# Sliding-attention values computed feature by feature and then transposed, in a one-core decoder step

## The chip, the cores and the metric

The kernel runs on one core of a Trainium2 chip. The metric is the time of one execution in device microseconds, the median of several. A profile of one execution gives every instruction of the engines: TensorE (PE, with its weight loads as PEld), VectorE (DVE), ScalarE (ACT), GpSimd (POOL), and the DMA queues that SyncE and the others issue.

## What is computed

One layer of a hybrid decoder on 512 prompt tokens, 16 meta tokens and 64 sample tokens, 592 in all. After a layer norm the stream goes through one wide projection, whose columns are the queries, keys and values of a sliding-window attention, the queries, keys and values of a gated linear attention, its decays and gates. Cut to what matters here:

```python
z = u @ w_in_l
q, k, v, gq, gk, gv, ga, gr, gate_pre = jnp.split(z, split_points(), axis=-1)
v = v.reshape(lead + (N_KV, HEAD_DIM))                      # 2 x 64 = 128 columns
log_a = jax.nn.log_sigmoid((ga @ w_alpha2_l + b_alpha_l).astype(jnp.float32)) / GLA_TAU
y_attn = swa_prompt(q, k, v, attn_sink[l])                  # windowed attention uses v
```

The two branches are merged, projected, normalised, sent through a mixture of 32 experts (two per token) and normalised again. The values `v` are also an output (the last window).

## The kernel before

Everything is float32. A product is made of three TensorE matmuls per 128 rows of the contraction: both operands are split into a rounded high part and a remainder, and high x high, high x low and low x high are summed in PSUM (`split_product`, L1726 to L1728). The contraction of 1024 has 8 such pieces, so one job is 24 matmuls into one PSUM bank.

A job has one of two shapes. A **feature job** (L1730) loads 128 weight columns as the stationary operand and streams half of the tokens (288, 296, 256 or 320) past it; its result has features on the partitions. A **token job** (L1739) loads a tile of up to 128 tokens of the stream as the stationary operand and streams the weight columns; its result has tokens on the partitions. The 592 tokens are five tiles, four of 128 and one of 80.

The order of the work is written out by hand: `job_order` (L74) lists all jobs in the order in which TensorE makes them, with the engine that drains each (A is ACT, V is DVE). The place in that list gives a job's bank (number modulo 8) and the counts of the semaphores; TensorE waits before a job until the job eight places earlier is drained (`open_bank`). Each engine's program is a straight list of instructions, run in order.

The stretch that matters lies some 60 to 100 us after the start. TensorE makes there, in order: decay jobs for heads 2 and 3 (L1766), keys (`k`, two feature jobs, L1800), values (`v`, five token jobs of 128 columns, L1802), then the queries and keys of the linear attention (`gq`, `gk`, eight feature jobs each). A weight chunk of 256 columns comes by a SyncE DMA into a ring of four slots; ACT writes its high part (`high`, L830), DVE the remainder (`low`, L1172), and TensorE waits for that with `wait_split`. Keys and values share the chunk `kv`; the first `gq` jobs need `gq0`. `weight_chunks` (L152) names for every chunk the job that uses it last, which frees the slot and the place of the high part.

DVE's program in this stretch has these steps: `decay(2)` and `decay(3)` (L1218 to L1226, six instructions each; they wait for the logarithms that ACT makes, L908), `low("gq0")`, the five drains of `v` (L1145, copies out of PSUM), `apply_decay(2)`, `apply_decay(3)` (L1231 to L1236), `low("gq1")`, and then the drains of `gq` (L1266). In code:

```python
            decay(3)
            low("gq0")
            for i in range(TILES):
                r = ROWS_ALL[i]
                drain(("v", i), v[0:r, i, :], bank(("v", i))[0:r, 0:P])
            apply_decay(2)
```

GpSimd waits for the last `v` drain, moves rows of `v` for the attention and stores the new values (L679 to L684); the attention begins at about 153 us.

Of the kernel before, what the change touches and what calls it, by code (L numbers as in the profile page):

```python
# [19 lines left out]
P = 128  # L20
# [66 lines left out]
def job_order():  # L87

    o = []
    def turned(i):  # L90
        return [(("hT", i, 0), "A"), (("hT", i, 1), "V")]

    def queries(jobs):
        return [(("q", t, x), "A") for t, x in jobs]

    o += turned(0) + turned(1) + queries([(0, 0)]) + turned(2) + queries([(1, 0)]) + turned(3) + turned(4)
    o += queries([(2, 0), (3, 0)])
    o += [(("ga", x), "V") for x in range(2)]
    for g in (0, 1):
        o += [(("la", g, x), "A") for x in range(2)]  # L100
    o += queries([(t, 1) for t in range(4)])
    for g in (2, 3):
        o += [(("la", g, x), "A") for x in range(2)]
    o += [(("k", x), "A") for x in range(2)]
    o += [(("v", i), "V") for i in range(TILES)]
    o += [(("gq", g, x), "V") for g in range(GH) for x in range(2)]
    o += [(("gk", g, x), "V") for g in range(GH) for x in range(2)]
    o += [(("gv", 0, i), "V") for i in range(TILES)]
    o += [(("ktok", 0), "V"), (("ktok", 1), "V")]
    o += [(("kbT", x), "A") for x in range(2)]  # L110
    n = len(UNITS)
    for u in range(n + 3):
        if u < n:
            o.append((("s", u), "V"))
        if u < len(BETWEEN):
            o.append((("gv",) + BETWEEN[u], "V"))
        if 0 <= u - 2 < n:
            o.append((("pT", u - 2), "A"))
        if 0 <= u - 3 < n:
            o.append((("o", u - 3), "V"))  # L120
    for g in range(GH):
        o += [(("keT", g, 0), "A"), (("keT", g, 1), "A"), (("att", g), "V")]
        beside = beside_states(g)
        for c in range(-1, NCH):
            o.append((("U", g, c), "V"))
            if c >= NCH - len(beside):
                key = beside[c - NCH + len(beside)]
                o.append((key, "A" if g else "V"))
        o += [(("go", g, i), "A") for i in range(4)]
        o += [(("gso", g), "A")]  # L130
        o += [(("sU", g, x), "V") for x in SU_ORDER]
    o += [(("gr", t, x), "A") for t in (3, 7) for x in range(2)]
    o += [(("yT", i, x), "V") for i in range(TILES) for x in range(2)]
    for y in range(4):
        for n, eng in (("gA", "A"), ("gB", "A"), ("bA", "V"), ("bB", "V")):
            o += [((n, m, x), eng) for m in (2 * y, 2 * y + 1) for x in range(2)]
    o.append((("mix", 0, 0), "V"))
    for i in range(TILES + 1):
        if i + 1 < TILES:
            o.append((("mix", 0, i + 1), "V"))  # L140
        if i >= 2:
            o.append((("rt", i - 2), "V"))
        if i < TILES:
            o.append((("mix", 1, i), "V"))
        if i:
            o += [(("h1T", i - 1, 0), "A"), (("h1T", i - 1, 1), "V" if i == TILES else "A")]
    o.append((("rt", TILES - 1), "V"))
    o += [(("cnt",), "V"), (("pos",), "V"), (("tbl",), "V"), (("tbw",), "V")]
    return o


def weight_chunks():  # L152

    return ([("q0", ("q", 1, 1)), ("ga", ("ga", 1)), ("q1", ("q", 3, 1)), ("kv", ("v", 4)),
             ("gq0", ("gq", 1, 1)), ("gq1", ("gq", 3, 1)), ("gk0", ("gk", 1, 1)), ("gk1", ("gk", 3, 1))]
            + [(f"gv{x}", ("gv", x, 4)) for x in (0, 2, 3, 1)] + [(f"gr{x}", ("gr", x + 4, 1)) for x in range(4)]
            + [(n + str(y), (job, 2 * y + 1, 1)) for y in range(4)
               for n, job in (("gatesA", "gA"), ("gatesB", "gB"), ("brA", "bA"), ("brB", "bB"))])


def layout():

    at = {}
    top = 0
    for n, w in (("const", CONST_W), ("vec", VEC_W), ("lng", D), ("lnb", D), ("wrt", KC * 36), ("small", 256),
                 ("ring", (RING + 2) * SLOT), ("hT", KC * T), ("gq", GH * TQ), ("gk", GH * T), ("gv", TILES * D),
                 ("yaT", 4 * TQ), ("osb", TILES * D), ("R", 11264)):
        at[n] = top
        top += -(-w * 4 // 32) * 32
    at["end"] = top  # L170

    def inside(base, items):
        x = at[base]
        for n, w in items:
            at[n] = x
            x += -(-w * 4 // 32) * 32
        return x

    gla_end = inside("R", [("kem", 2 * 5 * P), ("Sp", 9 * 256), ("s0", 8 * 256), ("kes", 8 * P),
                           ("qz", 576), ("junk", 256)])  # L180


    at["am"] = at["const"] + 4 * CONST["bias"][0]
    assert 2 * 576 <= CONST["bias"][1]
    assert gla_end <= at["R"] + 4 * (11200 - 5 * T)
    at["hlo_r"] = at["R"] + 4 * (11200 - 5 * T)
    at["hlo_ln"] = at["lng"]

    e1 = inside("R", [("qT", 4 * SEQ), ("qs", 4 * NS), ("kT", T), ("v", TILES * P), ("vm", P), ("vn", 8 * P), ("ktok", 2 * P), ("X", 0)])
    assert inside("X", [("dx", 2 * T), ("dt", 2 * T), ("den", 2 * T)]) <= top  # L190
    assert inside("X", [("S", 3 * 512), ("PT", 3 * 512), ("sbk", 8 * P), ("sbv", 8 * P), ("kbT", 8 * P), ("stat", 3 * 16)]) <= top
    assert inside("R", [("sgA", 4 * HQ), ("sgB", 4 * HQ), ("ya_hi", 4 * TQ)]) <= top
    assert inside("R", [("h1", TILES * D), ("h1T", 8 * TQ)]) <= top
    at["gaT"] = at["yaT"]

    inside("yaT", [("rs", 4 * TQ)])

    GU, DN, mid = KC * 512 * 4, 2 * D * 4, at["ring"] + 4 * 4 * SLOT
    for x, n in ((0, 0), (GU, 1), (3 * GU, 2)):
        at[f"wgu{n}"] = mid + x  # L200
    at["wd0"], at["wd1"], at["wd2"] = mid + 2 * GU, mid + 2 * GU + DN, mid + 4 * GU - DN
    at["wgu2"] = mid + 2 * GU + 2 * DN
    at["wd2"] = at["wgu2"] + GU
    assert at["wd2"] + DN <= at["yaT"]
    at["wgu3"], at["wd3"], at["wd4"] = at["ring"], at["ring"] + GU, at["ring"] + GU + DN
    assert at["wd4"] + DN <= mid
    at["wgu4"], at["onepair"] = at["osb"], at["osb"] + GU
    assert at["onepair"] + 4 * 10 * 3 * COLS <= at["R"]
    inside("h1", [("Xg", NX * D), ("Yt", NY * D)])
    at["wgu5"], at["wd5"] = at["h1T"], at["h1T"] + GU  # L210
    assert at["wd5"] + DN <= top
    inside("yaT", [("sil", F), ("act", F), ("aT", F)])
    at["XT"] = at["rowhot"] = at["const"] + 4 * CONST["bias"][0]
    assert at["XT"] % 32 == 0 and at["rowhot"] + 4 * 10 * P <= at["const"] + 4 * CONST["cmask"][0]
    inside("hT", [("y0", TILES * D)])
    inside("osb", [("y1", TILES * D)])
    inside("h1", [("junk2", D)])
    return at


def decoder_kernel(nc, A, O):
# [15 lines left out]
    with ctx:  # L237
# [5 lines left out]
        def sb(name, shape, dt=f32):  # L243

            n = 1
            for x in shape[1:]:
                n *= x
            views.append(name)
            ap = nc.alloc_sbuf_tensor_at(f"{name}_{len(views)}", [P, n], dt, offset=arena_base + AT[name])[:, :]
            if len(shape) == 3:  # L250
                ap = ap.rearrange("p (a b) -> p a b", b=shape[2])
            if len(shape) == 4:
                ap = ap.rearrange("p (a b c) -> p a b c", b=shape[2], c=shape[3])
            return ap
# [37 lines left out]
        qs = sb("qs", [P, NB_S, 4 * T_S])  # L292
        qT, kT, v, vm = sb("qT", [P, 4, SEQ]), sb("kT", [P, T]), sb("v", [P, TILES, P]), sb("vm", [P, P])
        vn, ktok = sb("vn", [P, 8, P]), sb("ktok", [P, 2, P])
        gaT = sb("gaT", [P, T])
        dx, dt_, den = sb("dx", [P, 2, T]), sb("dt", [P, 2, T]), sb("den", [P, 2, T])
        S, PT = sb("S", [P, 3, 512]), sb("PT", [P, 3, 4 * P])
        sbk, sbv, kbT = sb("sbk", [P, 8, P]), sb("sbv", [P, 8, P]), sb("kbT", [P, 8, P])
# [50 lines left out]
        def bank(key):  # L349
            return psum[INDEX[key] % NBANK]  # L350
# [769 lines left out]
        def _(dve):  # L1120
# [47 lines left out]
            def low(n):  # L1168

                dve.wait_ge(w_hi, CHUNKS.index(n) + 1)  # L1170
                src, dst, high = flat(n) if n != "q0" else second_queries()
                dve.tensor_tensor(dst, src, high, ALU.subtract).then_inc(w_split, 1)  # L1172
# [75 lines left out]
            apply_decay(1)  # L1248
            decay(2)
            decay(3)  # L1250
            low("gq0")
            for i in range(TILES):
                r = ROWS_ALL[i]
# [456 lines left out]
        def _(pe):  # L1710
# [86 lines left out]
            wait_split(pe, "kv")  # L1797
            w = parts("kv")
            for x in range(2):
                feature_job(("k", x), w, slice(0, P), x * HA, HA)  # L1800
            for i in range(TILES):
                token_job(("v", i), w, slice(P, 2 * P), i)  # L1802
            for n, wd_ in (("gq", HQ), ("gk", HA)):
                for g in range(GH):
                    if g % 2 == 0:
# [462 lines left out]
```

## Time and profile before

| what | value |
|---|---|
| median of 3 runs (lowest to highest) | 941.45 us (941.17 to 942.42) |
| the profiled execution | 940.79 us |
| its span, first to last instruction | 939.0 us |
| mean granted TensorE clock | 0.953 of full speed |
| PE busy | 823.9 us, 88% of the span |
| DVE, ACT, POOL busy | 408.7, 276.3, 73.9 us |

The profiled execution lasted 1.79 us longer than its span and lies 0.66 us below the median of the three runs. Busy time counts an engine's instructions from start to end; matmuls overlap in their pipeline, so the pace of a row of matmuls is read from their starts, not from their durations. An engine's timeline lists instructions in order of time, with the idle time before one and what ended it in square brackets.

### The profile page before, as it was taken

To read this page: it belongs to the slowest core of one execution; us is meant where nothing else is said; L and a number is where in the kernel's file an instruction comes from. 1 tells how busy PE (TensorE), PEld (TensorE's weight loads), DVE (VectorE), ACT (ScalarE), POOL (GpSimd) and SP (SyncE) were. 2 spreads that over 40 slices of the span, in tenths; PEclk is the share of its full clock that TensorE was granted. 3 is DMA by queue.
4 is the path that set the end of the run, shared out by engine and by line. 5 is a ranking of instruction groups with operands and counts; after the bars stand their busy time and mean duration, and the time that the engine had idled before them with its cause. 6 is when DMAs were issued, how large, how long until landed. Compare 5 with 4: busy or idle time off the path is not lost.

```text
span 939.0 us, 12914 instructions
## 1 busy us (share of the span) xinstructions
PE 823.9 (88%) x5348; PEld 641.1 (68%) x5348; DVE 408.7 (44%) x790; ACT 276.3 (29%) x532; POOL 73.9 (8%) x96
## 2 busy tenths in 40 slices
PE   2899999998999999999999989997999887677840
PEld 2799999876778878899999988877533332222210
DVE  5546634579525555732314156558022212111118
ACT  6476112345324346522222233111211111010113
POOL 1203100000001100000000000001011100101010
PEclk8999999998699999999999999998899999999975
DMA  9341622110114342222222165159999999999936
GB/s 320 103 135 52 224 87 65 46 46 1 45 52 140 99 132 73 90 69 90 68 90 68 46 224 191 45 185 369 365 407 410 414 412 413 415 413 414 414 141 240
DMA packets 75625, 178.74 MB, mean 190 GB/s; under 512 B 8208, under 2 KB 43248, under 8 KB 71328
## 3 DMA queue, kind: packets, MB, share of 16 engines
q1 hardware_dynamic: 64048, 144.47, 41.7%
q0 software_dynamic: 10832, 31.04, 9.4%
q10 hardware_dynamic: 688, 2.43, 0.7%
q8 instruction: 42, 0.69, 0.3%
q14 instruction: 15, 0.12, 0.0%
HBM read 165.34 MB, written 21.36 MB: 199 GB/s over the span
## 4 chain that ended last, share of the span: by engine, by line
PE 64%; SPq 19%; DVE 8%; DMA 3%; ACT 3%; issue 2%; POOL 0%; ACTq 0%; POOLq 0%; DVEq 0%
PE bank L1726 16%; PE bank L1727 15%; PE bank L1728 15%; SPq L580 14%; SPq L588 4%; PE bank L2114 3%; DMA wgu<-in_w_exp_up 2%; PE bank L1936 1%; PE bank L1836 1%; PE bank L1956 1%; PE bank L1965 1%; PE bank L2032 1%; PE bank L2138 1%; PE bank L1949 1%; PE bank L1974 1%
## 5 line engine op out<-in xcount | busy, mean ns | idle before, releaser
L1726 PE MATMUL bank<-hT,ring 128*128 128x288 f32 (+4 forms) x608 | 183.2, 301 | 9.3 <-POOL osb L667 6.7
L1728 PE MATMUL bank<-hT,ring 128*128 128x288 f32 (+4 forms) x608 | 180.8, 297 | 0.0
L2114 PE MATMUL bank<-wgu,XT 128*64 128x512 f32 x512 | 118.6, 610 | 28.9 <-DMA wgu<-in_w_exp_up 27.2
L1726 PEld LDWEIGHTS bank<-hT,ring 128*128 128x128 f32 (+1 forms) x608 | 114.2, 188 | 15.7 <-issue 12.1
L1728 PEld LDWEIGHTS bank<-hT,ring 128*128 128x128 f32 (+1 forms) x608 | 114.4, 188 | 0.6
L2114 PEld LDWEIGHTS bank<-wgu,XT 128*64 128x64 f32 x512 | 38.1, 140 | 106.9 <-issue 81.1
L1172 DVE TENSOR_TENSOR ring<-ring,ring 128x2048 fp32r<-128x2048 f32 (+2 forms) x32 | 66.9, 2091 | 98.3 <-ACT ring L830 98.2
L830 ACT ACTIVATE ring<-ring 128x2048 fp32r<-128x2048 f32 (+2 forms) x32 | 55.1, 1724 | 108.8 <-PE bank L1728 108.8
L2138 PE MATMUL bank<-wd,aT 128*64 128x512 f32 x256 | 58.5, 597 | 14.5 <-issue 12.9
L1727 PE MATMUL bank<-hlo_r,ring 128*128 128x288 f32 x240 | 70.7, 295 | 0.0
L1727 PE MATMUL bank<-osb,ring 128*128 128x296 f32 (+4 forms) x224 | 67.9, 303 | 0.0
L1658 DVE TENSOR_TENSOR act<-bank,sil 128x256 f32<-128x256 f32 x16 | 6.8, 425 | 136.9 <-PE bank L2124 122.7
L1087 ACT ACTIVATE sil<-bank 128x256 f32<-128x256 f32 x16 | 6.2, 384 | 185.8 <-PE bank L2114 185.8
L1726 PE MATMUL bank<-ring,hT 128*128 128x256 f32 (+3 forms) x200 | 57.4, 287 | 0.4 <-ACT hlo_ln L991 0.4
L1727 PE MATMUL bank<-ring,hT 128*128 128x256 f32 (+3 forms) x200 | 56.0, 280 | 0.0
L2138 PEld LDWEIGHTS bank<-wd,aT 128*64 128x64 f32 x256 | 19.2, 136 | 42.3 <-issue 40.7
L1727 PEld LDWEIGHTS bank<-hlo_r,ring 128*128 128x128 f32 x240 | 45.2, 188 | 0.0
L1728 PE MATMUL bank<-ring,osb 128*128 128x256 f32 (+3 forms) x160 | 44.1, 277 | 0.0
L1727 PE MATMUL bank<-hlo_ln,ring 128*128 128x288 f32 x144 | 42.6, 296 | 0.0
L1727 PEld LDWEIGHTS bank<-osb,ring 128*128 128x128 f32 (+1 forms) x224 | 42.1, 188 | 0.6
L1726 PEld LDWEIGHTS bank<-ring,hT 128*128 128x128 f32 (+1 forms) x200 | 36.8, 184 | 5.0 <-issue 3.3
L1728 PE MATMUL bank<-gv,ring 128*128 128x288 f32 x128 | 37.7, 295 | 0.0
(361 smaller groups left out, 1532.3 us busy)
## 6 DMA issues: line engine op xcount, KB each, us to landing
wgu<-in_w_exp_gate SPq DMA_DIRECT2D x64, 512.0 KB, 16.1
wgu<-in_w_exp_up SPq DMA_DIRECT2D x64, 512.0 KB, 16.9
wd<-in_w_exp_down SPq DMA_DIRECT2D x32, 1024.0 KB, 17.6
ring<-in_w_in SPq DMA_DIRECT2D x17, 1024.0 KB, 5.1
ring<-in_w_in SPq DMA_DIRECT2D x8, 512.0 KB, 4.5
s<-in_state_gla POOLq DMA_DIRECT2D x4, 1024.0 KB, 6.1
out<-s POOLq DMA_DIRECT2D x4, 1024.0 KB, 5.1
ring<-in_w_gla_br SPq DMA_DIRECT2D x4, 1024.0 KB, 5.2
```

Of the source, the lines that this page charges most:

```text
L580: sp.dma_start(wgu[n][a][:, half, kcs], src).then_inc((wg_in if part == 0 else wg_in2)[n], 16)
L588: sp.dma_start(wd[n][a][:, :, :], A["w_exp_down"][0][e, :, :].rearrange("e (p k) n -> p (e k) n", p=P))\
L830: act.activation(dst, src, ACT.Copy).then_inc(w_hi, 1)
L1172: dve.tensor_tensor(dst, src, high, ALU.subtract).then_inc(w_split, 1)
L1726: pe.matmul(out, sh, mh, start=first, stop=False)
L1727: pe.matmul(out, sh, ml, start=False, stop=False)
L1728: return pe.matmul(out, sl, mh, start=False, stop=last)
L1836: ins = pe.matmul(bk[:, c:c + 256], q, kT[rows, (a - 1) * P:(a + 1) * P], start=True, stop=True)
L1936: ins = pe.matmul(bk[:, 0:HV], kem[r:r + 64, b, c // 2, :], gv[r:r + 64, c // 2, gcol], start=True, stop=True)
L1949: pe.matmul(bk[:, 0:HV], am[:, b, i * P:i * P + P], gv[:, i, gcol], start=True, stop=False)
L2114: ins = pe.matmul(bk[t, :].rearrange("p (h f) -> p h f", h=2), XT[:, kc, t], wgu[n][a][:, :, kc, :], start=(kc == 0), stop=(kc == KC - 1))
L2138: ins = pe.matmul(psum[5 + half][t, :], aT[:, kc, t], wd[n][a][:, kc, 512 * half:512 * half + 512], start=(kc == 0), stop=(kc == 1))
```

## The change

The values become two feature jobs, `("vf", 0)` and `("vf", 1)`, of 296 tokens each, made like the keys and ahead of them from the same chunk. DVE drains them into a new buffer `vT` (features on the partitions), after `decay(3)` and ahead of `low("gq0")`. TensorE then makes the two key jobs, waits for the second `vT` drain, and turns `vT` with five transposes into the five PSUM banks in which the token jobs left `v` before. The five drains of `v` and all that follows stay as they are. The last use of chunk `kv` is now the second key job. `vT` lies beside `gaT`, in a region that is free at that time. Two more jobs in the list shift all later jobs by two banks.

```diff
     o += queries([(t, 1) for t in range(4)])
     for g in (2, 3):
         o += [(("la", g, x), "A") for x in range(2)]
+    o += [(("vf", x), "V") for x in range(2)]
     o += [(("k", x), "A") for x in range(2)]
     o += [(("v", i), "V") for i in range(TILES)]
...
-    return ([("q0", ("q", 1, 1)), ("ga", ("ga", 1)), ("q1", ("q", 3, 1)), ("kv", ("v", 4)),
+    return ([("q0", ("q", 1, 1)), ("ga", ("ga", 1)), ("q1", ("q", 3, 1)), ("kv", ("k", 1)),
...
-    at["gaT"] = at["yaT"]
+    at["gaT"], at["vT"] = at["yaT"], at["yaT"] + 4 * T
...
             decay(2)
             decay(3)
+            for x in range(2):
+                drain(("vf", x), vT[:, x * HA:x * HA + HA], bank(("vf", x))[:, 0:HA])
             low("gq0")
...
             for x in range(2):
+                feature_job(("vf", x), w, slice(P, 2 * P), x * HA, HA)
+            for x in range(2):
                 feature_job(("k", x), w, slice(0, P), x * HA, HA)
+            wait_job(pe, ("vf", 1))
             for i in range(TILES):
-                token_job(("v", i), w, slice(P, 2 * P), i)
+                r = ROWS_ALL[i]
+                full(pe.transpose(open_bank(("v", i))[0:r, 0:P], vT[:, i * P:i * P + r], ident))
```

On DVE, from the last instructions of `decay(3)` on, the program before reads as follows (`ring` is the weight chunk of `low`, `dx` and `dt` belong to the decays, `bank` is PSUM).

```order
L1218 SCALAR_TENSOR_TENSOR dx_84<-dx_84,dt_85 128x592
L1219 SCALAR_TENSOR_TENSOR dt_85<-const_49,dx_84 128x592
L1226 TENSOR_SCALAR dx_84<-dx_84 128x592
L1172 TENSOR_TENSOR ring_57<-ring_55,ring_57 128x2048
L1145 COPY v_79<-bank 128x128 x4
L1145 COPY v_79<-bank 80x128
```

Of the change, at the same place:

```order
L1219 SCALAR_TENSOR_TENSOR dx_85<-dx_85,dt_86 128x592
L1220 SCALAR_TENSOR_TENSOR dt_86<-const_49,dx_85 128x592
L1227 TENSOR_SCALAR dx_85<-dx_85 128x592
L1146 COPY vT_84<-bank 128x296 x2
L1173 TENSOR_TENSOR ring_57<-ring_55,ring_57 128x2048
L1146 COPY v_79<-bank 128x128 x4
L1146 COPY v_79<-bank 80x128
```

Two copies have come between the last decay and the remainder of `gq0`; the copies of `v` stay behind it.

On TensorE, the first matmul of each job carries the job's waits. From the first key job on, these first matmuls read before (the keys, the five token jobs, the first `gq` job):

```order
L1726 MATMUL bank<-hT_58,ring_57 128x296 [waits act_drained,w_split]
L1726 MATMUL bank<-hT_58,ring_57 128x296 [waits act_drained]
L1726 MATMUL bank<-ring_57,hT_58 128x128 [waits act_drained]
L1726 MATMUL bank<-ring_57,hT_58 80x128 [waits act_drained]
L1726 MATMUL bank<-hT_58,ring_57 128x288 [waits act_drained,w_split]
```

Of the change, the first matmul of the last key job, the transposes and the first `gq` job:

```order
L1729 MATMUL bank<-hT_58,ring_57 128x296 [waits act_drained]
L1809 MATMUL bank<-const_49,vT_84 128x128 [waits act_drained,dve_drained]
L1809 MATMUL bank<-const_49,vT_84 128x128 [waits act_drained] x3
L1809 MATMUL bank<-const_49,vT_84 80x128 [waits dve_drained]
L1729 MATMUL bank<-hT_58,ring_57 128x288 [waits dve_drained,w_split]
```

The five token jobs are gone; in their place stand transposes whose first waits for DVE (`dve_drained`), which the jobs here did not do before.

## Rows read from the trace of the kernel before

**Rows 1.** The page: span, busy time by engine, and the granted clock by slice.
```profile
span 939.0 us, 12914 instructions
PE 823.9 (88%) x5348; PEld 641.1 (68%) x5348; DVE 408.7 (44%) x790; ACT 276.3 (29%) x532; POOL 73.9 (8%) x96
PEclk8999999998699999999999999998899999999975
```
**Rows 2.** The chain that ended last, between 60 and 95 us: shares by engine and line.
```profile
by line: PE bank L1726 32.0%; PE bank L1728 31.3%; PE bank L1727 31.0%; PE bank L1766 6.2%
```
**Rows 3.** PE's timeline: start, us, engine, line, operation, out<-in, stationary, moving.
```profile
66.54 0.40 PE L1726 MATMUL bank<-hT,ring 128*128 128x296 f32 x1
...
73.17 0.22 PE L1726 MATMUL bank<-ring,hT 128*128 128x128 f32 x1
...
83.83 0.23 PE L1726 MATMUL bank<-ring,hT 128*80 128x128 f32 x1
...
85.56 0.34 PE L1726 MATMUL bank<-hT,ring 128*128 128x288 f32 x1
```
**Rows 4.** DVE's timeline, 73 to 93 us.
```profile
75.97 0.78 DVE L1218 SCALAR_TENSOR_TENSOR dx<-dx,dt 128x592 f32<-128x592 f32 x1 [5.47 <-ACT dt L908]
...
82.65 0.47 DVE L1226 TENSOR_SCALAR dx<-dx 128x592 f32<-128x592 f32 x1
83.04 2.29 DVE L1172 TENSOR_TENSOR ring<-ring,ring 128x2048 fp32r<-128x2048 f32 x1
85.24 1.07 DVE L1145 COPY v<-bank 128x128 f32<-128x128 f32 x5
...
88.14 2.28 DVE L1172 TENSOR_TENSOR ring<-ring,ring 128x2048 fp32r<-128x2048 f32 x1
90.35 0.45 DVE L1266 SCALAR_TENSOR_TENSOR gq<-bank,gq 128x288 f32<-128x288 f32 x1
92.19 0.46 DVE L1266 SCALAR_TENSOR_TENSOR gq<-bank,gq 128x288 f32<-128x288 f32 x1 [1.39 <-PE bank L1728]
92.56 1.22 DVE L1241 TENSOR_TENSOR gv<-gv,lng 128x1024 f32<-128x1024 f32 x1
```
**Rows 5.** DVE's timeline at 42 us: a copy of 296 columns out of PSUM.
```profile
42.61 0.45 DVE L1145 COPY gaT<-bank 16x296 f32<-16x296 f32 x1 [5.05 <-PE bank L1728]
```
**Rows 6.** PE's timeline at 151 us: transposes of 128 columns.
```profile
151.38 0.27 PE L1818 MATMUL bank<-const,kT 128*128 128x128 f32 x1
151.49 0.27 PE L1819 MATMUL bank<-const,kT 128*64 128x128 f32 x1
```
**Rows 7.** PE's timeline: starts after long waits.
```profile
21.05 0.55 PE L1726 MATMUL bank<-hT,ring 128*128 128x256 f32 x1 [6.65 <-POOL osb L667]
...
33.40 0.39 PE L1726 MATMUL bank<-hT,ring 128*128 128x256 f32 x1 [2.40 <-DVE ring L1172]
```
**Rows 8.** Stretches: us, busy us of PE, PEld, DVE, ACT, POOL, PEclk, DMA share, GB/s.
```profile
18.10:21.10 3.00, 0.05 (x1) 0.08 (x1) 2.53 (x7) 2.70 (x7) 2.51 (x2) 0.50 0.95 399
21.10:24.90 3.80, 3.80 (x18) 3.80 (x19) 3.66 (x8) 2.05 (x5) 0.00 (x0) 0.50 1.00 399
24.90:28.00 3.10, 3.10 (x29) 3.10 (x29) 2.65 (x7) 2.03 (x6) 0.00 (x0) 1.00 0.74 235
33.40:36.80 3.40, 3.40 (x28) 3.40 (x29) 2.90 (x9) 2.11 (x6) 1.30 (x1) 1.00 0.00 0
222.90:229.70 6.80, 6.75 (x25) 5.01 (x24) 5.47 (x17) 2.49 (x10) 0.00 (x0) 0.50 0.00 0
```
**Rows 9.** PE's timeline: the same matmul at half and at full clock.
```profile
49.06 0.47 PE L1728 MATMUL bank<-hT,ring 128*128 128x320 f32 x1
49.33 0.47 PE L1726 MATMUL bank<-hT,ring 128*128 128x320 f32 x1
...
53.12 0.31 PE L1728 MATMUL bank<-hT,ring 128*128 128x320 f32 x1
53.27 0.31 PE L1726 MATMUL bank<-hT,ring 128*128 128x320 f32 x1
```

More of the change, by code:

```diff
@@ L294, in decoder_kernel @@
         vn, ktok = sb("vn", [P, 8, P]), sb("ktok", [P, 2, P])
-        gaT = sb("gaT", [P, T])
+        gaT, vT = sb("gaT", [P, T]), sb("vT", [P, T])
         dx, dt_, den = sb("dx", [P, 2, T]), sb("dt", [P, 2, T]), sb("den", [P, 2, T])
```

## The prediction

> **What bounds the kernel here.** I read the page first, then the chain that ended last, then the timelines of PE and DVE side by side around the change. The page [rows 1] says only that PE is busy 88% of the span. What counts is the stretch that the change touches: between 60 and 95 us the chain runs on PE alone [rows 2], without a wait. So 1 us less of PE's work there would end the kernel 1 us earlier, as long as nothing else comes to stand in its place. That is the question for the second view, DVE's timeline [rows 4]. DVE is idle for 5.47 us until ACT's logarithm is there at 75.97, and from then on it runs without a gap: `decay(2)` and `decay(3)` to 83.04 (where the next instruction starts), then `low("gq0")` from 83.04 for 2.29 us, to 85.33, then the drains of `v`. PE starts its first `gq` job, which needs `gq0`, at 85.56 [rows 3]. PE and DVE thus come to this point within 0.23 us of each other. The five value jobs are on the chain, but DVE's line beside them is as good as equally long.
>
> **What PE saves.** The five token jobs run from 73.17 to 85.56 [rows 3], 12.39 us: 96 matmuls of a full tile from 73.17 to 83.83, one every 0.111 us, and 24 of the short tile in 1.73 us. In their place come two feature jobs of 296 columns. The two key jobs are the same matmuls and take 73.17 - 66.54 = 6.63 us [rows 3]. Then five transposes, one every 0.11 us (151.38 to 151.49) [rows 6], together 0.55 us. PE's own work falls by 12.39 - 6.63 - 0.55 = **5.2 us**.
>
> **What DVE gets.** Two copies of 128x296 out of PSUM, ahead of `low("gq0")`. One such copy lasts 0.45 us [rows 5]; behind a drain of nearly that width DVE starts its next instruction after 92.56 - 92.19 = 0.37 us [rows 4]. So the two put 0.74 us between `decay(3)` and `low("gq0")`. Their input is early enough: the two `vf` jobs take the place of the key jobs and end at about 73.2. But DVE runs its list in order, and `decay(3)` stands ahead of them; it ends no earlier than before, since the logarithms hang on the decay jobs, which are made before the change begins. The copies start at 83.04, the second ends at 83.04 + 0.37 + 0.45 = 83.86, `low("gq0")` starts at 83.78 and ends at 86.07.
>
> **What PE then waits for.** It is through with the keys at 66.54 + 2 x 6.63 = 79.80. There it stands before the new wait for `("vf", 1)` until 83.9, 4.1 us. The transposes take it to 84.4 (85.0 at half clock), and then it stands before `wait_split` for `gq0`. That ends at 86.07; after the same instruction's end at 33.34 PE went on at 33.40 [rows 7], so 0.06 us later, 86.13. The first `gq` job, with all of PE's work behind it, starts 86.13 - 85.56 = **0.57 us later** than before. All 5.2 us are lost in two waits. Bounds: if the copies took no time of DVE's, PE would start at 85.33 + 0.06 = 85.39, 0.17 us earlier than before; if they stood end to end, 0.90 us, at 86.29, 0.73 us later.
>
> **What costs nothing, and why.** The `v` drains find their banks full at about 84.5, ahead of their turn at 86.0; their 1.07 us [rows 4] are the same work as before. `apply_decay` and `low("gq1")` slide by 0.74 us, from 88.14 to 88.9; PE needs `gq1` only after four `gq` jobs, some 13 us after its start at 86.13, and the cover is about 8 us. ACT drains the keys 6.6 us later and reads nothing from them before the attention at 153 us. GpSimd's moves of `v` wait for the last drain and come under 1 us later, also for the attention. SyncE's queue gets the slot of `kv` free at 79.8 in place of 85.5, for a chunk that is needed far later: nothing. PSUM: the waits of `open_bank` now look at other jobs, all drained before 83.9.
>
> **The clock.** The second cost is that PE's wait is long. From 79.80 to 86.13 it has 0.55 us of work in 6.33 us. In this trace PE stood still for 6.65 us before 21.05 [rows 7]; the granted clock was 0.50 (1.2 GHz) by 18.1 and came back to 1.00 (2.4 GHz) at 24.9, after PE had worked again for 3.85 us [rows 8]. After a wait of 2.40 us the clock stayed at 1.00 [rows 7, 8]. Ours is in two pieces but nearest in sum to the first. At half clock a 320-column matmul starts every 0.27 us, at full clock every 0.15 [rows 9]; so 0.45 of each us at half clock is lost. 3.8 us of `gq` work at half clock lose **1.7 us**. Lower bound 0 (no fall); upper bound 6.8 us at half clock, as at 222.9 to 229.7 [rows 8], which is 3.0 us.
>
> A rule of the Trainium skill stands against the change here: "TensorE: Matmul & The Clock Gate", section "HAM oscillation", says that PE re-throttles over a long gap and that the work behind it starts cold. By the rule the fall is sure and the sum is the one below; by the 2.40 us wait alone it would stay at the 0.57.
>
> **The sum.** 940.79 of the profiled execution + 0.57 + 1.7 = 943.06. That execution lies 0.66 us under the median of the three runs, so on the footing of the median 941.45 + 2.27 = 943.72; I say **943.7 us**. All work after 86 us hangs on PE's progress (the chain shows no other start), so a delay there arrives at the end in full; the expert weights too are fetched when PE's projections free their places.
>
> **The rivals.**
> *The clock holds (0.14).* For it: the wait is broken by the transposes, and 2.40 us did nothing to the clock. Against: 4.1 us without a matmul is well over 2.40. Then only 0.57 is added: 942.0 us, which counts as no change.
> *The half clock lasts longer (0.12).* The transposes and the first `gq` matmuls could fall so that PE is not yet seen as busy, and 222.9 to 229.7 shows 6.8 us at half clock under work. Then 0.57 + 3.0: 945.0 us. A later stretch that has its own falls of the clock could add the same by shifting against them.
> *The gain goes through (0.05): faster.* PE would save its 5.2 us if `vT` and the remainder of `gq0` were both ready when it asks: the copies done by 79.8 and `low("gq0")` by 80.4. The point that decides is the end of `decay(3)`; it would have to move from 83.04 to about 77.4. Against it: `decay(2)` starts at 75.97 on ACT's release and the two take 7.07 us. Then 941.45 - 5.2 = 936.2 us. The same Trainium skill page, section "Back-to-back issue gap", would also cap this prize: it gives the gap of an isolated matmul as its columns over 2.4 GHz plus 2.5 ns, by which 120 matmuls of 128 columns take an estimated 6.7 us, 48 of 296 columns 6.0 and the transposes 0.3, a saving of 0.4 us and a time of 941.1. The rows do not agree with that for 128 columns: 0.111 us each [rows 3].
> *It does nothing (0.03).* The order of instructions shows the two jobs in and five out, so this needs the delay to be absorbed later, and I see no wait behind 86 us that does not hang on PE: 941.5 us.
>
> **How the numbers follow.** The forecast itself gets 0.66. Its own spread comes from the length of the half clock, 1.5 to 5 us of work, 0.7 to 2.3 us lost: 942.7 to 944.3. A measurement of this kernel can tell about 0.2% from no change, that is 1.9 us, or 943.3 us; two thirds of the forecast's cases lie above (0.42), one third below (0.24). Slower by over 0.2%: 0.42 + 0.12 = 0.54. Within 0.2%: 0.24 + 0.14 + 0.03 = 0.41. Faster: 0.05. The range takes in the clock that holds (942.0 less half a us for the spread of the three runs) and the longer half clock (945.0 and as much more): 941.5 to 945.6; left out are the gain and the tails.
>
> **What would show it.** Right: PE's timeline with a wait of about 4.1 us before the first transpose, released by the DVE copy of `vT`, and a second of about 1.7 us before the first `gq` matmul, released by DVE's `low`; the two copies starting where `decay(3)` ends, near 83.0; the first `gq` matmul near 86.1; the granted clock at 0.50 for some us after it, with `gq` matmuls nearly twice as far apart. Wrong: the first transpose right behind the keys at 79.8, or the first `gq` matmul before 85.5 (then the DVE line was not the bound); the clock at 1.00 through 80 to 92 us (then the second term is nothing); or a delay that is there at 100 us and gone at 153.

## The result, and the profile after

| what | before | after |
|---|---|---|
| median (lowest to highest, runs) | 941.45 us (940.58 to 942.42, 5) | 946.42 us (944.58 to 948.49, 5) |
| ratio, 95% interval | | 1.0044 (1.0028 to 1.0059) |
| the profiled execution, its span | 940.79, 939.0 us | 944.58, 942.8 us |
| mean granted clock | 0.953 | 0.957 |

The change made the kernel slower, by 2.6 to 5.5 us on 941.45. Two later measurements of the same program gave 946.07 and 945.21 us. The page of the changed kernel says little of this: PE's busy time fell by 6.1 us from the 823.9 of [rows 1], and the chain is still mostly PE's, though PE's share of it fell from 64% to 58% and DVE's rose from 8% to 11%.

```profile
span 942.8 us, 12783 instructions
PE 817.8 (87%) x5281; PEld 637.3 (68%) x5281; DVE 409.5 (43%) x792; ACT 276.0 (29%) x532; POOL 73.7 (8%) x96
PEclk9998999999699999999999999997899999999985
PE 58%; SPq 19%; DVE 11%; DMA 5%; ACT 4%; issue 2%; POOL 0%; POOLq 0%; ACTq 0%; DVEq 0%
```

The stretch of the change does. First DVE's timeline of the changed kernel (start, us, engine, line, operation), to be laid beside [rows 4]:

```profile
76.43 0.77 DVE L1219 SCALAR_TENSOR_TENSOR dx<-dx,dt 128x592 f32<-128x592 f32 x1 [5.47 <-ACT dt L909]
...
83.11 0.47 DVE L1227 TENSOR_SCALAR dx<-dx 128x592 f32<-128x592 f32 x1
83.49 0.83 DVE L1146 COPY vT<-bank 128x296 f32<-128x296 f32 x2
84.24 2.28 DVE L1173 TENSOR_TENSOR ring<-ring,ring 128x2048 fp32r<-128x2048 f32 x1
86.44 1.07 DVE L1146 COPY v<-bank 128x128 f32<-128x128 f32 x5
```

DVE waits the same 5.47 us for ACT, runs both decays, then the two copies, and starts `low("gq0")` 84.24 - 83.49 = 0.75 us behind the first of them. This execution came to the place 0.45 us later than the one before did: the second pair of decay jobs on PE (those of heads 2 and 3) starts at 64.81 in it and at 64.36 there. Now PE's timeline, beside [rows 3]:

```profile
80.01 0.29 PE L1731 MATMUL bank<-hT,ring 128*128 128x296 f32 x1
84.38 1.33 PE L1809 MATMUL bank<-const,vT 128*128 128x128 f32 x5 [4.08 <-DVE vT L1146]
86.58 0.61 PE L1729 MATMUL bank<-hT,ring 128*128 128x288 f32 x1 [0.87 <-DVE ring L1173]
86.98 0.44 PE L1730 MATMUL bank<-osb,ring 128*128 128x288 f32 x1
87.22 0.44 PE L1731 MATMUL bank<-hT,ring 128*128 128x288 f32 x1
...
90.58 0.31 PE L1730 MATMUL bank<-osb,ring 128*128 128x288 f32 x1
90.73 0.30 PE L1731 MATMUL bank<-hT,ring 128*128 128x288 f32 x1
```

The last matmul of the keys starts at 80.01 and ends at 80.30; from there PE stands 4.08 us before `vT`, and then 0.87 us before `gq0`. The `gq` matmuls that follow start 0.24 us apart (86.98, 87.22) and from 90.6 on 0.13 to 0.15 apart. From the second pair of decay jobs to the first `gq` matmul, PE needs 21.77 us where it needed 21.20: 0.57 us more, so all of the saved work is lost. The stretches of the changed kernel (us; busy us of PE, PEld, DVE, ACT, POOL; granted clock; DMA share; GB/s) give the clock:

```profile
79.80:83.80 4.00, 0.50 (x4) 0.26 (x2) 3.90 (x8) 3.40 (x8) 0.00 (x0) 1.00 0.59 172
84.40:86.60 2.20, 1.33 (x6) 0.89 (x6) 2.20 (x2) 2.20 (x3) 0.00 (x0) 0.50 0.18 59
86.60:90.60 4.00, 4.00 (x17) 4.00 (x18) 4.00 (x16) 0.43 (x1) 2.80 (x5) 0.50 0.02 3
90.60:95.00 4.40, 4.40 (x35) 4.40 (x35) 1.48 (x2) 0.00 (x0) 4.40 (x8) 1.00 0.12 29
385.00:387.00 2.00, 2.00 (x10) 2.00 (x9) 2.00 (x5) 1.86 (x3) 0.00 (x0) 0.50 0.00 0
222.00:262.00 40.00, 35.31 (x271) 26.85 (x272) 28.55 (x103) 14.69 (x44) 0.93 (x1) 0.79 0.09 27
```

At the end of the wait the clock goes to 0.50 (1.2 GHz). The transposes run at that level, and so do 4.0 us of `gq` work. Then it is back at 1.00 (2.4 GHz). That is what the prediction drew. The last two rows are for the section on why: a half-clock stretch at 385 us that the kernel before does not have, and one at 222 to 262 us in which the changed kernel has less half clock than before (0.79 here, 0.70 there).

### The profile page after: what moved, and what is told of

It reads as the page before. It is cut to its first block, busy times and chain, and to the rows that moved or that the text cites. A ratio compares the mean times of both kernels' runs of the same rounds, so it can differ in the third digit from the quotient of the medians.

```text
span 942.8 us, 12783 instructions
## 1 busy us (share of the span) xinstructions
PE 817.8 (87%) x5281; PEld 637.3 (68%) x5281; DVE 409.5 (43%) x792; ACT 276.0 (29%) x532; POOL 73.7 (8%) x96
## 4 chain that ended last, share of the span: by engine, by line
PE 58%; SPq 19%; DVE 11%; DMA 5%; ACT 4%; issue 2%; POOL 0%; POOLq 0%; ACTq 0%; DVEq 0%
PE bank L1729 15%; SPq L581 15%; PE bank L1730 14%; PE bank L1731 14%; SPq L589 4%; PE bank L2121 3%; DMA wgu<-in_w_exp_up 2%; PE bank L1943 1%; DMA ring<-in_w_out 1%; DVE ring L1173 1%; DMA ring<-in_w_q 1%; PE bank L1963 1%; PE bank L1843 1%; PE bank L1972 1%; PE bank L2039 1%
## 5 line engine op out<-in xcount | busy, mean ns | idle before, releaser
L1729 PE MATMUL bank<-hT,ring 128*128 128x288 f32 (+4 forms) x624 | 190.1, 305 | 10.3 <-POOL osb L668 6.8
L1731 PE MATMUL bank<-hT,ring 128*128 128x288 f32 (+4 forms) x624 | 187.5, 300 | 0.0
L2121 PE MATMUL bank<-wgu,XT 128*64 128x512 f32 x512 | 115.4, 596 | 31.3 <-DMA wgu<-in_w_exp_up 29.6
L1729 PEld LDWEIGHTS bank<-hT,ring 128*128 128x128 f32 (+1 forms) x624 | 119.1, 191 | 17.1 <-issue 12.2
L1731 PEld LDWEIGHTS bank<-hT,ring 128*128 128x128 f32 (+1 forms) x624 | 119.1, 191 | 0.6
L1730 PE MATMUL bank<-osb,ring 128*128 128x296 f32 (+4 forms) x240 | 73.6, 307 | 0.0
L1729 PE MATMUL bank<-ring,hT 128*128 128x256 f32 (+1 forms) x160 | 46.7, 292 | 0.4 <-ACT hlo_ln L992 0.4
L1730 PEld LDWEIGHTS bank<-osb,ring 128*128 128x128 f32 (+1 forms) x240 | 46.2, 193 | 0.6
L1730 PE MATMUL bank<-ring,hT 128*128 128x256 f32 (+1 forms) x160 | 45.2, 283 | 0.0
L1731 PE MATMUL bank<-gv,ring 128*128 128x288 f32 x128 | 37.8, 295 | 0.0
L1730 PE MATMUL bank<-gq,ring 128*128 128x288 f32 x128 | 37.7, 295 | 0.0
L1729 PE MATMUL bank<-gv,ring 128*128 128x288 f32 x128 | 37.7, 295 | 0.0
```

What stands on the lines that cost most here:

```text
L1729: pe.matmul(out, sh, mh, start=first, stop=False)
L1730: pe.matmul(out, sh, ml, start=False, stop=False)
L1731: return pe.matmul(out, sl, mh, start=False, stop=last)
L2121: ins = pe.matmul(bk[t, :].rearrange("p (h f) -> p h f", h=2), XT[:, kc, t], wgu[n][a][:, :, kc, :], start=(kc == 0), stop=(kc == KC - 1))
```

## The experiments

Each median stands beside that of the kernel before on the same chip, in the same session. The change ran three times in all (the result, e4, e9); e2 and e6 ran twice (e11 and e10 are their repeats), and e5 repeats the kernel before. One execution of each run was profiled.

| run | kernel | median us (runs) | before, us | ratio (95%) |
|---|---|---|---|---|
| e1 | change, PE's waits filled too far | 951.20 (6) | 941.69 | 1.0095 (1.0078 to 1.0113) |
| e2 | change, copies ahead of the decays | 945.79 (11) | 941.69 | 1.0044 (1.0030 to 1.0058) |
| e3 | e2 and the split of `gq0` early | 935.57 (6) | 941.69 | 0.9936 (0.9916 to 0.9955) |
| e4 | the change again | 946.07 (12) | 941.69 | 1.0035 (1.0022 to 1.0047) |
| e5 | before again | 941.62 (12) | 942.44 | 0.9997 (0.9984 to 1.0011) |
| e6 | change, waits filled | 942.68 (12) | 942.44 | 0.9997 (0.9985 to 1.0010) |
| e7 | before, PE 2.2 us later | 942.66 (12) | 942.44 | 1.0009 (0.9997 to 1.0022) |
| e8 | before, banks shifted by two | 945.48 (7) | 942.44 | 1.0036 (1.0023 to 1.0048) |
| e9 | the change, a third time | 945.21 (11) | 942.26 | 1.0031 (1.0020 to 1.0042) |
| e10 | e6 again | 941.30 (11) | 942.26 | 0.9988 (0.9976 to 1.0001) |
| e11 | e2 again | 944.76 (11) | 942.26 | 1.0021 (1.0007 to 1.0035) |
| e12 | before, the split of `gq0` early | 942.07 (12) | 942.26 | 0.9993 (0.9978 to 1.0007) |

### The change and the kernel before, measured again (e4, e9, e5)

The programs are the changed kernel (e4, e9) and the kernel before (e5), with no edit.

> The changed kernel once more, for a second profile and five more times. If the place where later falls of the clock happen is a matter of the run, the stretch from 60 to 100 us loses the same 2.3 us again and the later stretches differ from the first profile by up to 1.5 us each, either way. If the shifted order brings a steady loss of its own later, it is found at the same place in both profiles.

> The kernel before, unchanged, for a second profile. The five profiles of kernels with the two added jobs all take 220.0 to 220.8 us from the first transpose of the output of the linear attention (374.8 us in the kernel before) to the first transpose behind the output projection (592.7 us), the one profile of the kernel before takes 217.9. If that is a matter of the run (where the clock falls, how long a weight transfer takes), the second profile lies near 219 to 220.5 us; if the change makes it, at 217.9 again.

> The changed kernel a third time, on one chip with the filled kernel, so that the two can be compared directly. Theory A (0.57 us of late start and a half clock behind the wait): 2 to 2.5 us over the kernel before and 1.5 us or more over the filled kernel. Theory D (the change loses another 1.5 us or more in later stages, whatever the clock does near 86 us): 3.5 us or more over the kernel before, and the filled kernel 1.5 to 2 us over it too.

The loss stands in three sessions, on two chips at least, and by the ratios it is some 3 to 4 us. The piece from the second decay pair to the first `gq` matmul lasts 21.76 us in both repeats of the change and 21.20 in the repeat of before, so the 0.57 us are no chance of one profile.

### Filling PE's waits (e1, e6, e10): is it the clock?

Matmuls of the identity with itself, written into banks that the next job overwrites, keep PE at work while it waits. DVE's line stays as it is in the change.

```diff
+            fill(open_bank(("v", 0)), 18)
             wait_job(pe, ("vf", 1))
...
                 full(pe.transpose(open_bank(("v", i))[0:r, 0:P], vT[:, i * P:i * P + r], ident))
+            fill(open_bank(("gq", 0, 0)), 7)
```

In e1 the numbers were 36 and 14.

> The changed kernel, with TensorE kept busy in its two waits: 36 matmuls of the identity by itself behind the keys, into the bank of the first transpose, and 14 behind the transposes, into the bank of the first gq job. Their results are overwritten. Theory A (a wait on DVE of 0.57 us, and a half clock behind the idle time, which makes the rest): the first gq job starts as late as in the changed kernel, no fall of the clock between 80 and 95 us, and the time is 941.45 + 0.57 = 942.0 us, some 1.7 us or more under the changed kernel. Theory B (what is beyond 0.57 us comes from elsewhere, from the shifted banks or from transfers that are met later): the time stays at 945 to 946 us although the clock holds.

e1 was mis-sized: one such product shows as two matmuls of 0.112 us, so that 36 of them, meant for the 4.1 us of the wait, took 8.2 us, and the transposes started at 88.93. Its 951.2 us tell only that work laid there does not vanish.

> As the first filling run, but 18 and 7 matmuls of the identity in place of 36 and 14: in float32 each shows as two matmuls of 0.112 us, so that 36 overfilled the wait with 8.2 us. 18 fill 4.0 of the 4.1 us, 7 fill 1.6 us. Theory A: the clock stays at 1.00 from 80 to 95 us, the first gq job starts 0.5 to 0.7 us later than in the kernel before, and the time is 0.6 us over the kernel before plus whatever the changed kernel loses after 374 us, 942.0 to 943.5 us. Theory C (the clock has no part in it, the late start is all): as the changed kernel, 945.5 us or more.

> The filled kernel (18 and 7 matmuls of the identity in the two waits) again, beside the changed kernel. Theory A: 0.2 to 0.6 us over the kernel before. Theory D: 1.5 to 2 us over it.

With half as many, PE's timeline in e10 reads:

```profile
82.10 4.18 PE L1808 MATMUL bank<-const 128*128 128x128 f32 x36
86.33 0.77 PE L1814 MATMUL bank<-const,vT 128*128 128x128 f32 x5
86.93 1.73 PE L1808 MATMUL bank<-const 128*128 128x128 f32 x14
88.53 0.40 PE L1729 MATMUL bank<-hT,ring 128*128 128x288 f32 x1
88.77 0.29 PE L1730 MATMUL bank<-osb,ring 128*128 128x288 f32 x1
```

Two stretches of e10 (columns as above):

```profile
82.50:86.70 4.20, 4.15 (x37) 3.96 (x37) 4.10 (x9) 4.11 (x10) 0.00 (x0) 1.00 0.80 246
88.50:92.30 3.80, 3.80 (x30) 3.78 (x29) 3.80 (x16) 0.49 (x1) 2.55 (x4) 1.00 0.03 8
```

The same two of e9, the change on the same chip, whose first `gq` matmul comes at 88.90:

```profile
82.50:86.70 4.20, 0.13 (x1) 0.00 (x0) 4.10 (x9) 3.94 (x9) 0.00 (x0) 0.87 0.71 216
88.50:92.30 3.80, 3.40 (x14) 3.40 (x15) 3.80 (x17) 0.86 (x1) 2.17 (x3) 0.50 0.01 2
```

In 88.5 to 92.3 e10 has 30 matmuls at 1.00; e9 has 14 in its 3.4 us of work at 0.50. The first `gq` matmul is equally late in both against the kernel before (21.76 us from the second decay pair). Yet e10 takes 941.30 us and e9 945.21 beside it: 3.9 us less, for useless work in the place of a wait. So the late start by itself costs nothing that can be measured. The half clock behind the wait accounts for 1.6 of the 3.9 us: by so much the two profiles differ up to 151 us. The rest arises behind 375 us, where the two profiles differ by about 3 us (table in the next section), and e11 below loses nearly as much there with the clock at 1.00 near 86 us; so it is not shown that the whole loss hangs on this half clock. (In e6's profile the first `gq` matmul came 1.72 us late, 22.92 us from the second decay pair: a half-clock stretch at 68.2 to 71.6 us had slowed the jobs ahead of it.)

### Delaying PE without idling it (e7)

```diff
                 token_job(("v", i), w, slice(P, 2 * P), i)
+            bk = open_bank(("gq", 0, 0))
+            for _ in range(10):
+                pe.matmul(bk[:, 0:P], ident, ident, start=True, stop=True)
```

> The kernel before with 10 matmuls of the identity ahead of the first gq job, 2.25 us of work of TensorE at full clock, and nothing else changed. It delays all that follows as much as the changed kernel's two terms together (2.27 us), without a wait, a fall of the clock or other banks. If a delay there arrives at the end in full and no more: 941.45 + 2.25 = 943.7 us. If a shift of the later stages by such an amount brings further losses (as the changed kernel's 4 to 5 us suggest): 945 us or more.

The first `gq` matmul came 2.20 us later (23.40 in place of 21.20) with the clock at 1.00, and the kernel is 0.2 us slower in the median. The interval of the ratio reaches from 0.3 us faster to 2.1 us slower, so a delay that arrives in full, 2.2 us, lies only just outside it. At this place a delay of PE thus did not arrive at the end in full, against what the prediction said. Where it went stands in the next section.

### Moving the copies (e2, e11), the split of `gq0` (e12), and both (e3)

The copies into DVE's idle time, ahead of the decays (e2, e11):

```diff
+            for x in range(2):
+                drain(("vf", x), vT[:, x * HA:x * HA + HA], bank(("vf", x))[:, 0:HA])
             decay(2)
             decay(3)
-            for x in range(2):
-                drain(("vf", x), vT[:, x * HA:x * HA + HA], bank(("vf", x))[:, 0:HA])
             low("gq0")
```

> The changed kernel with the two copies of vT moved ahead of the two decays on DVE, where DVE was idle. Theory A: the transposes follow the keys at once, near 79.8 us, and TensorE waits for the remainder of gq0 only, which is ready at 85.33 us as in the kernel before; its first gq job starts 0.1 to 0.2 us earlier than before. It still stands idle for 5 us, so the clock falls, which costs 0.7 to 2.3 us: 942.0 to 943.6 us. Theory B' (the copies ahead of gq0's remainder are the whole cost): at or under the kernel before, 941.3 us.

> The two copies of vT ahead of the decays, a second time. Theory A: the first gq job starts as in the kernel before and only the half clock is paid, 0.7 to 2.2 us over the kernel before, under the changed kernel by about 0.5 us. Theory D: 3 us or more over the kernel before, as in the first run (4.1 us).

The transposes then follow the keys without a wait, and the whole wait moves in front of `gq0`. PE's timeline in e2:

```profile
80.24 0.71 PE L1809 MATMUL bank<-const,vT 128*128 128x128 f32 x5
85.93 0.61 PE L1729 MATMUL bank<-hT,ring 128*128 128x288 f32 x1 [4.99 <-DVE ring L1173]
86.34 0.44 PE L1730 MATMUL bank<-osb,ring 128*128 128x288 f32 x1
86.58 0.44 PE L1731 MATMUL bank<-hT,ring 128*128 128x288 f32 x1
```

The first `gq` matmul is now 0.18 us earlier than in the kernel before (21.02 against 21.20), as the prediction's lower bound for copies that cost DVE nothing had it (0.17). The kernel is slower all the same. In e2's profile the clock falls behind the wait (0.24 us between matmuls), which loses 1.9 us up to 151 us, and the stretch from 375 to 593 us adds 2.8. In e11's profile, the fastest of its eleven executions (942.69 us), a half-clock stretch at 67.7 us had already made the keys late; the gap was only 3.44 us long, and the clock stayed at 1.00 in it and behind it:

```profile
82.85:86.29 3.44, 0.00 (x1) 0.00 (x1) 3.41 (x6) 3.37 (x8) 0.00 (x0) 1.00 0.85 258
86.29:90.00 3.71, 3.71 (x28) 3.71 (x29) 3.71 (x16) 2.73 (x3) 2.49 (x4) 1.00 0.15 47
```

Still it lost 2.4 us from 375 to 593 us. The medians lie 4.1 and 2.5 us above the kernel before, so the place of DVE's two copies ahead of `low("gq0")` is not what makes the change slow.

For e12 the high part of `gq0` on ACT goes ahead of the logarithms and its remainder on DVE ahead of `decay(2)`, in the kernel before:

```diff
-            logs((2, 3))
             high("gq0")
+            logs((2, 3))
...
+            low("gq0")
             decay(2)
             decay(3)
-            low("gq0")
```

> The kernel before, with its token jobs, and gq0 split early as in the kernel that won: its high part ahead of the logarithms of heads 2 and 3 on ACT, its remainder ahead of the two decays on DVE. TensorE is busy with the values until 85.56 us, so the remainder was not late there: no change, 0 to 0.2 us under the kernel before. If the earlier split is what won by itself: 3 us or more under it.

Nothing moves: PE is busy with the token jobs until the same moment (21.20 us). e3 has both edits in the changed kernel, DVE's order being `low("gq0")`, the copies, the decays:

> As the run before it, and the high part of gq0 made by ACT ahead of the logarithms of heads 2 and 3, its remainder by DVE ahead of the copies of vT, also in DVE's idle time. Theory A: TensorE has no wait between the keys and the queries; its first gq job starts at 80.4 in place of 85.56 us, the clock holds, and all of the 5.2 us come through: 936.2 us. Rival: the logarithms come 1.9 us later, and the remainder of gq1 or the drains become the next wait, some 3 us: 939 us.

DVE's timeline in e3:

```profile
71.22 2.29 DVE L1173 TENSOR_TENSOR ring<-ring,ring 128x2048 fp32r<-128x2048 f32 x1 [0.76 <-ACT ring L831]
73.43 0.83 DVE L1146 COPY vT<-bank 128x296 f32<-128x296 f32 x2
77.30 0.78 DVE L1219 SCALAR_TENSOR_TENSOR dx<-dx,dt 128x592 f32<-128x592 f32 x1 [3.04 <-ACT dt L909]
```

PE's timeline in e3, from the last matmul of the keys on:

```profile
79.52 0.29 PE L1731 MATMUL bank<-hT,ring 128*128 128x296 f32 x1
79.66 0.71 PE L1809 MATMUL bank<-const,vT 128*128 128x128 f32 x5
80.12 0.38 PE L1729 MATMUL bank<-hT,ring 128*128 128x288 f32 x1
80.33 0.29 PE L1730 MATMUL bank<-osb,ring 128*128 128x288 f32 x1
```

Both inputs are there when PE asks, no wait is left and the clock holds. The first `gq` matmul comes 15.79 us behind the second decay pair, 5.41 us earlier than before, and the kernel takes 935.57 us, 6 us under the kernel before (by the interval 4.2 to 7.9). This version beats both kernels.

### The two extra banks (e8)

The kernel before with two empty jobs in the places of `vf` (a transpose of the identity each; DVE drains 8 columns of them behind `low("gq0")`):

```diff
             low("gq0")
+            for x in range(2):
+                drain(("vf", x), vT[:, x * HA:x * HA + 8], bank(("vf", x))[:, 0:8])
...
+                full(pe.transpose(open_bank(("vf", x))[:, 0:P], ident, ident))
```

> The kernel before with two empty jobs in the list at the place of the two new ones: one transpose of the identity each, drained by DVE as 8 columns, behind the remainder of gq0. All later jobs use banks shifted by two, the work grows by 0.2 us on TensorE and on DVE. If the shifted banks cost something after 374 us: 943 us or more, and 220 us in the stretch named with the repeated kernel before. If not: 941.5 to 941.9 us.

This test does not isolate the banks. The bank of the fifth token job now waits for the empty drain, which stands behind `low("gq0")` on DVE: PE waited 1.27 us there, and the clock fell again, at 87 us. So its 945.48 us say nothing of the shift alone. What can be read is the later part: from the transposes of the gated linear attention's output (L1989) to those before the router (L2055) it takes 217.7 us, the kernel before 217.9. The shifted banks cost nothing there.

## Why the prediction was right and wrong

**The local steps held.** DVE ran the copies behind `decay(3)` (0.75 us, forecast 0.74). The first wait was 4.08 us, forecast 4.1, and the `gq` start 0.57 us late, forecast 0.57. The second wait was 0.87 us, not 1.7, because the transposes ran at half clock and took the rest of that time themselves. The clock was at 0.50 for 4.0 us of `gq` work, forecast 3.8. From the last of the decay jobs to the first transposes of the sliding attention (L1818 of the kernel before) the changed kernel lost 2.4, 2.1 and 2.2 us (first profile, e4, e9) where my two terms made 2.27. So the direction and the local mechanism were right.

On the clock, the Trainium skill, "TensorE: Matmul & The Clock Gate", section "HAM oscillation", says that PE re-throttles over a long gap. In the three profiles of the change and in e2 the trace agrees (0.50 behind 4.08 and 4.99 us). In e11 the clock stayed at 1.00 behind a gap of 3.44 us, so the fall was less than sure at that length. By the formula for an isolated matmul in the same page's section "Back-to-back issue gap" the prize of the change would have been an estimated 0.4 us; the section itself says that this formula under-counts narrow matmuls. With the waits gone, PE won 5.41 us in e3, so the rows were right.

**The step that failed** is the last one: "All work after 86 us hangs on PE's progress ... so a delay there arrives at the end in full." It put the shift of later falls of the clock and of later waits for transfers at nothing, and no row bore that out: the chain had been read from 60 to 95 us only [rows 2], and from 693 to 894 us it runs in the kernel before mostly on the SyncE queue, which fetches the expert weights (L580, L588). The median of 946.42 lies 0.8 us above my range. The shifts against the profile of before, in us, in each of four stretches (starts of the same matmuls, L1766, L1818, L1989, L2055 and L2138 of the kernel before, the last of the decay jobs as zero):

| stretch, us of before | change | e4 | e9 | e11 | e3 | e10 (filled) | e7 (delay) | e5, e12 |
|---|---|---|---|---|---|---|---|---|
| 66 to 151 | +2.4 | +2.1 | +2.2 | -0.1 | -5.4 | +0.6 | +2.2 | 0, 0 |
| 151 to 375 | -1.3 | -1.7 | -1.7 | -1.6 | -1.1 | -0.7 | -1.6 | 0, -0.1 |
| 375 to 593 | +2.3 | +2.2 | +2.6 | +2.4 | +2.2 | -0.4 | -0.5 | -0.3, -0.2 |
| 593 to 683 | +0.4 | +0.4 | +0.3 | +0.4 | -1.1 | +0.4 | -0.3 | +0.4, +0.1 |
| sum | +3.8 | +3.0 | +3.4 | +1.0 | -5.5 | -0.1 | -0.2 | 0, -0.2 |

Behind 683 us two profiles of one kernel differ by 1 to 2 us (e5 from before, e4 from the first profile of the change), so the table stops there.

So the 2.1 to 2.4 us did not simply go through to the end; a part of them came back, and more was added. Each of the two has a place in the profile.

*What came back* lies in 222 to 262 us, where every one of these kernels has its longest half-clock stretch, the end of the span apart. That window in the kernel before:

```profile
222.00:262.00 40.00, 38.82 (x280) 30.19 (x280) 26.04 (x94) 14.05 (x42) 0.93 (x1) 0.70 0.09 28
```

In e12, in which nothing changed for PE:

```profile
222.00:262.00 40.00, 37.03 (x264) 28.12 (x263) 27.92 (x102) 14.70 (x44) 0.93 (x1) 0.70 0.09 27
```

In e4, the change again:

```profile
222.00:262.00 40.00, 37.19 (x279) 28.70 (x278) 28.02 (x101) 14.70 (x44) 0.93 (x1) 0.74 0.09 27
```

And in e7, the plain delay:

```profile
222.00:262.00 40.00, 37.16 (x276) 28.29 (x275) 28.30 (x101) 14.68 (x44) 0.93 (x1) 0.74 0.08 28
```

A clock of 0.70 over 40 us is 24 us at half clock, 0.74 is 20.8, and the 0.79 of the change is 16.8. Where it is 0.70 (e5 and e8 too) nothing came back. Where it is higher, some did, but not in proportion: 1.3 us in the change, 1.6 and 1.7 in e4, e7 and e9 (0.74 as well), 0.7 in e10, which also has 0.74. It goes by which of the two half-clock stretches in the window is shorter. They last 6.8 and 17.1 us in before, e5, e12 and e8; the first is missing in the change, e1, e2 and e3 (1.1 to 1.3 us came back); it lasts 3.4 us in e10 and e6 (0.7 and 0.8); the second lasts 13.7 us in e4, e9, e7 and e11 (1.6 to 1.7). All 14 profiles fit. These kernels issue the same instructions there. The plain delay of e7 was enough to change the pair, and the change and e4, the same program, differ in it; what decides it is not shown beyond that.

*What was added* lies in 375 to 593 us and has two parts. The first is a fall of the clock at 384 us, which costs 1.56 us by the starts of ACT's high parts (L830) from 395 us on. The changed kernel's PE timeline there:

```profile
384.37 0.44 PE L1731 MATMUL bank<-hT,ring 128*128 128x288 f32 x1
384.61 0.44 PE L1729 MATMUL bank<-hT,ring 128*128 128x288 f32 x1
...
387.80 0.29 PE L1731 MATMUL bank<-hT,ring 128*128 128x288 f32 x1
387.93 0.30 PE L1729 MATMUL bank<-hT,ring 128*128 128x288 f32 x1
```

And the kernel before, in which matmuls of the same size run on at full clock there:

```profile
384.43 0.30 PE L1726 MATMUL bank<-hT,ring 128*128 128x288 f32 x1
384.56 0.29 PE L1727 MATMUL bank<-hlo_ln,ring 128*128 128x288 f32 x1
```

All three profiles of the change have this fall (383 to 386 us), and so have e1, e2 and e11; before, e5, e12, e6, e10, e8 and e3 do not. e7 and e11 have it with no fall at 86, so the half clock at 86 is not needed for it. In e7 a plain delay of PE brought it; but e8, whose PE was later still (3.2 us at 151), does not have it, so what decides it stays open. (In e7 a fall that the others have at 557 to 570 us is missing in return, and the row of the table is negative.) The second part is PE's wait for the attention's output (`osb`), in which the transfer of `w_out`, the weights of the next projection, ends. In the waits of the changed kernel, and then of the one before:

```profile
PE bank L1729 <- DVE osb L1469: 4.4, 1, 4.4
PE bank L1809 <- DVE vT L1146: 4.1, 1, 4.1
```

```profile
PE bank L1726 <- DVE osb L1466: 3.6, 1, 3.6
```

It is 4.4, 4.3 and 4.7 us in the change, e4 and e9, 4.4 in e11 and e3, 3.4 in e12 and 3.2 in e10. The last quarter of `w_out` lands 11.1 to 11.6 us after its issue in the three profiles of the change, 11.3 in e11 and e3, 10.7 in before, 10.5 in e12, 10.0 in e10. In those of them that land late a packet of the instruction queue lies in that time; whether it is the cause was not tried, and e7 has such a packet without the loss. This stays open. e3, without the fall at 384, lost 0.8 us in this wait and 1.3 us more by a fall at 557 us that lasted 6.8 us (3.4 us, at 564, in before); that makes up its 2.2.

My rival "the half clock lasts longer" had named the mechanism in half a sentence (a later stretch with falls of its own) and given it 945.0 us with 0.12. It should have been part of the forecast itself: in three profiles of three the later stretches moved by -1.7 to +2.6 us each, and the sum came out 0.8 to 1.5 us above the 2.27. "The clock holds" is e10, and there not even the 0.57 us that I gave it are left. "The gain goes through" is e3: forecast 936.2 us, measured 935.57, with 5.41 us won on PE against my 5.2. That the end agrees so well is partly luck: on the way the lead moved by -1.1, +2.2 and -1.1 us. It needed exactly the two inputs that the rival named, and no earlier end of `decay(3)`, since both can stand ahead of it.

## What to carry to other kernels

Before shortening the work of the engine that is the bound, look up in the other engines' in-order lists when they deliver what it needs next. If they deliver just in time, the saving becomes a wait, and here a wait of 4 us on PE was followed by 4 us of work at half clock. Put the new drain, and the preparation of the next input, into the other engine's idle time (here 5.47 us of DVE's, in the same edit); the change alone lost some 3 to 4 us, the reorder alone gave nothing, and both together won 6.

## What the runs showed of the hardware that I had not expected

- The granted clock of a later stretch can change with an edit far ahead of it that leaves its work as it is. A plain delay of PE by 2.2 us at 86 us (e7) went with a mean clock of 0.74 in place of 0.70 at 222 to 262 us and a fall of 3.4 us at 383 us (1.56 us of time) that the three profiles of before, e5 and e12 do not have; it cost 0.2 us in the end. A difference of 1 or 2 us between two versions of such a kernel is therefore no price of the edit by itself.
- Five transposes at the end of the wait did not bring the clock back: it was 0.50 from 84 to 90.6 us.
- A plain float32 product of 128x128 by 128x128 shows as two matmuls of 0.112 us each (4.18 us for 36), where one matmul of a split product with 128 columns takes 0.111 us [rows 3].
